# Renumbered blocks, Gram products that alternate row halves, and a W stage in groups of two chunk pairs

**Profiler page.** How to read it: one execution, slowest core, us unless ns; L and a number is a source line. 1 busy time by engine, 2 the same in 40 slices (tenths; PEclk the granted TensorE clock), 3 DMA queues, 4 the chain that set the end, 5 groups by cost and what they waited for, 6 DMA issues and landing times.

```text
span 669.1 us, 10767 instructions; the slowest of 8 cores (666.3 to 669.1 us)
## 1 busy us (share of the span) xinstructions
PE 613.0 (92%) x4055; PEld 522.9 (78%) x4055; DVE 458.8 (69%) x858; ACT 313.6 (47%) x595; POOL 215.9 (32%) x163
## 2 busy tenths in 40 slices
PE   0669799999987899999999999999999899999997
PEld 0558578888875778787888778787887799999996
DVE  3499998892578766886678667775552357777775
ACT  4511212122465767486666857483642273333331
POOL 0043542120046443351425343442100043444431
PEclk9959899999997799999999999999999998888887
DMA  8987089955500001000100001000205199999400
GB/s 246 335 288 218 23 227 305 306 208 189 157 1 1 8 1 64 2 9 1 64 1 1 1 1 64 1 1 1 97 1 189 59 306 340 344 338 343 158 1 31
DMA packets 16690, 82.54 MB, mean 123 GB/s; under 512 B 1664, under 2 KB 2432, under 8 KB 13824
## 3 DMA queue, kind: packets, MB, share of 16 engines
q1 hardware_dynamic: 16640, 81.86, 37.5%
HBM read 81.33 MB, written 0.52 MB: 122 GB/s over the span
## 4 chain that ended last, share of the span: by engine, by line
PE 77%; DVE 11%; ACT 3%; DMA 3%; issue 2%; SPq 2%; POOL 1%; DVEq 0%; ACTq 0%
PE ps L1100 73%; DMA adat<-adaw 3%; DVE X L663 3%; PE ps L1182 2%; DVE X L667 2%; PE ps L1372 1%; DVE junk L643 1%; DVE sh L823 1%; SPq L259 1%; SPq L263 1%; POOL wlo L1021 0%; SPq L253 0%; SPq L269 0%; ACT L556 0%; POOL LO L1030 0%
## 5 line engine op out<-in xcount | busy, mean ns | idle before, releaser
L1100 PEld LDWEIGHTS ps<-h,slot 128*128 128x128 f32 x704 | 95.9, 217 | 3.5 <-issue 1.7
L1100 PE MATMUL ps<-h,slot 128*128 128x130 f32 x704 | 96.2, 303 | 1.5 <-DVE h L977 1.5
L1094 POOL TENSOR_TENSOR dlo<-slot,dhi 128x1024 fp32r<-128x1024 f32 x22 | 51.9, 2360 | 133.2 <-ACT dhi L596 133.2
L466 ACT ACTIVATE XR<-ps 128x512 fp32r<-128x512 f32 x144 | 78.9, 597 | 12.8 <-PE ps L1100 10.4
L643 DVE SCALAR_TENSOR_TENSOR junk<-adat,cond 128x1024 f32<-128x1024 f32 x40 | 66.9, 1672 | 14.4 <-DMA adat<-adaw 12.0
L861 DVE TENSOR_TENSOR Pm<-ps,con 128x256 fp32r<-128x256 f32 x80 | 33.7, 423 | 38.7 <-PE ps L1100 37.8
L1073 POOL TENSOR_TENSOR Tr<-Tr,con 128x256 fp32r<-128x256 f32 x32 | 23.3, 727 | 114.4 <-DVE Tr L873 114.4
L823 DVE SCALAR_TENSOR_TENSOR sh<-sh,pend,ps 64x64 f32<-64x64 f32 x128 | 35.7, 279 | 35.0 <-PE ps L1100 32.9
L1100 PE MATMUL ps<-XR,Pm 128*128 128x256 f32 (+1 forms) x320 | 55.8, 298 | 0.0
L1100 PE MATMUL ps<-HI,whi 128*128 128x512 f32 x144 | 46.9, 408 | 5.7 <-POOL LO L1030 5.3
L1005 DVE TENSOR_TENSOR alo<-gu,ahi 128x128 fp32r<-128x128 f32 x22 | 45.5, 2066 | 0.8
(11 more groups left out here) (235 smaller groups left out, 1376.0 us busy)
## 6 DMA issues: line engine op xcount, KB each, us to landing
slot<-wffn SPq DMA_DIRECT2D x22, 1536.0 KB, 21.4
adat<-adaw SPq DMA_DIRECT2D x40, 512.0 KB, 6.5
wring<-wown SPq DMA_DIRECT2D x5, 1024.0 KB, 6.2
wraw<-wpre SPq DMA_DIRECT2D x9, 512.0 KB, 5.7
X<-xF SPq DMA_DIRECT2D x4, 1024.0 KB, 11.9
adas<-adaw SPq DMA_DIRECT2D x8, 512.0 KB, 14.0
wo<-wout SPq DMA_DIRECT2D x4, 1024.0 KB, 5.7
con<-consts SPq DMA_DIRECT2D x1, 736.0 KB, 9.0
```

The lines of the kernel that those rows point to most:

```text
L466: act.activation(XR[:, 4 * g + 2 * b:4 * g + 2 * b + 2, :, :].rearrange("p a b c -> p (a b c)"), ps[:, 2 * g + b, :], ACT.Copy).then_inc(s ...
L1094: pool.tensor_tensor(dlo[:, f % 4, :], slots[f % RING][:, 2 * D:], dhi[:, f % 4, :].bitcast(F32), ALU.subtract).then_inc(sem("dlo"), 1)
L1100: return pe.matmul(dst, lhsT, rhs, start=start, stop=stop, skip_group_check=True)
```

**Starting point.**

| what | value |
|---|---|
| time, median of 3 | 672.55 us (672.22 to 673.61) |
| span of the profiled execution, slowest core | 669.1 us |
| spans of all cores | 666.3 to 669.1 us |
| PE busy | 613.0 us (92%) |
| DVE busy | 458.8 us (69%) |
| ACT busy | 313.6 us (47%) |
| POOL busy | 215.9 us (32%) |
| chain that ended last | PE 77%, DVE 11% |

**Task.**

```python
def step(state, inp):
    r_t, w_t, k_t, v_t, a_t, b_t = inp
    sa = jnp.einsum('bhvk,bhk->bhv', state, a_t)
    state = (state * w_t[:, :, None, :] + sa[..., None] * b_t[:, :, None, :]
             + v_t[..., None] * k_t[:, :, None, :])
    y_t = jnp.einsum('bhvk,bhk->bhv', state, r_t)
    return state, y_t
...
s0 = jnp.zeros((B, H, N, N), jnp.float32)
_, y = lax.scan(step, s0, (tm(r), tm(w), tm(k), tm(v), tm(a), tm(b)))
```

**Change tried.** Blocks were numbered 4 x head + chunk pair; now a function numbers them so that one pair of banks holds two chunk pairs of both heads. The Gram products come in two calls of four matmuls instead of four calls of two, and within a call the row half changes with every matmul. The W products come in two calls, each for two chunk pairs: first the products that write half of the partitions, for both, then those with Km. VectorE masks two banks in a row.

```diff
--- before.py
+++ after.py
@@ -226,6 +226,10 @@
         HALVES = (slice(0, CH), slice(CH, P))
 
         jv, hval = vec[:, V_JV:V_JV + NJ * J_N], vec[:, V_HVAL:V_HVAL + HALO]
+
+        def block_of(hh, cp):
+
+            return 4 * (cp // 2) + 2 * hh + cp % 2
 
         def unit(it):
             return it // 2, it % 2
@@ -892,25 +896,23 @@
                     squares_low(it + 1)
                 if begin:
                     within(0)
+                    within(1)
                 if it == 0:
                     own_mix(R_TILE + 3)
                     normed(0)
                 chain_s(it - 2, 6)
-                if begin:
-                    within(1)
-                if it == 0:
-                    normed(1)
                 if end:
                     fixed(0)
                 if it == 0:
-                    normed(2)
+                    normed(1)
                 if begin:
                     within(2)
+                    within(3)
+                if it == 0:
+                    normed(2)
                 if end:
                     fixed(1)
                 chain_s(it - 2, 7)
-                if begin:
-                    within(3)
                 if it == 0:
                     for e in range(QCH):
                         attended(e)
@@ -1341,29 +1343,34 @@
                         last = mm(ps[:, 4 + g, n * P:(n + 1) * P], Tr[pi % 2][:, q, :], Er[:, q, :], start=(n == 0))
                     last.then_inc(sem("fix_mm"), 1)
 
-                def w_mm(cp):
+                def w_mm(g):
 
                     pe.wait_ge(sem("xf"), pi * 2 + 2)
-                    need(pe, "wd", pi * NCP + cp - 1 if cp > 1 else 0)
-                    b = 4 + cp % 2
-                    for hh in range(2):
-                        mm(ps[HALVES[hh], b, 0:P], nat[pi % 2][:, cp, 1, HALVES[hh]], Xf[:, 4 * hh + cp, :])
-                    for hh in range(2):
-                        last = mm(ps[:, b, (1 + hh) * P:(2 + hh) * P], Km[pi % 2][:, 4 * hh + cp, :], Xf[:, 4 * hh + cp, :], start=False)
-                    last.then_inc(sem("wd_mm"), 1)
-
-                def am_mm(b):
-
-                    hh, r = b // 2, HALVES[b // 2]
+                    need(pe, "wd", pi * NCP + 2 if g else 0)
+                    for n in range(2):
+                        cp = 2 * g + n
+                        for hh in range(2):
+                            mm(ps[HALVES[hh], 4 + n, 0:P], nat[pi % 2][:, cp, 1, HALVES[hh]], Xf[:, block_of(hh, cp), :])
+                    for n in range(2):
+                        cp = 2 * g + n
+                        for hh in range(2):
+                            last = mm(ps[:, 4 + n, (1 + hh) * P:(2 + hh) * P], Km[pi % 2][:, block_of(hh, cp), :], Xf[:, block_of(hh, cp), :], start=False)
+                        last.then_inc(sem("wd_mm"), 1)
+
+                def am_mm(g):
+
                     pe.wait_ge(sem("scaled"), it * 3 + 3)
                     if end:
-                        pe.wait_ge(sem("tr"), pi * 2 + hh + 1)
+                        pe.wait_ge(sem("tr"), pi * 2 + g + 1)
                     else:
-                        pe.wait_ge(sem("s_ev"), QCH - 1 + hh)
+                        pe.wait_ge(sem("s_ev"), QCH - 1 + g)
                     for n in range(2):
-                        cp = 2 * (b % 2) + n
-                        last = mm(ps[:, b, n * 256:(n + 1) * 256], ar[r, cp * P:(cp + 1) * P], kb[r, 2 * cp:2 * cp + 2, :, :].rearrange("p c k t -> p (c k t)"), start=(n == 0))
-                    last.then_inc(sem("am_mm"), 1)
+                        cp = 2 * g + n
+                        for hh in range(2):
+                            r = HALVES[hh]
+                            last = mm(ps[:, 2 * g + hh, n * 256:(n + 1) * 256], ar[r, cp * P:(cp + 1) * P], kb[r, 2 * cp:2 * cp + 2, :, :].rearrange("p c k t -> p (c k t)"), start=(n == 0))
+                            if n:
+                                last.then_inc(sem("am_mm"), 1)
 
                 def lt_mm(g):
 
@@ -1466,25 +1473,21 @@
                     need(pe, "aro", 2 * (it // 2))
                     kk_sum(it + 1)
                 chain_s(it - 2, 6)
-                if begin:
-                    am_mm(1)
                 if not begin:
                     pe.wait_ge(sem("tr"), pi * 2 + 2)
                     out_tiles(0, OUT_A // 4)
                 if end:
                     fix(0)
-                chain_u(it - 2, 7)
                 if not begin:
                     out_tiles(OUT_A // 4, OUT_A // 2)
                 if begin:
-                    am_mm(2)
+                    am_mm(1)
+                chain_u(it - 2, 7)
                 if end:
                     fix(1)
                 chain_s(it - 2, 7)
                 if not begin:
                     out_tiles(OUT_A // 2, OUT_A)
-                if begin:
-                    am_mm(3)
                 if it == 0:
 
                     pe.wait_ge(sem("own_mixed"), NOWN - G_TILE)
@@ -1502,13 +1505,11 @@
                     turn(it, 0)
                 if end:
                     w_mm(0)
-                    w_mm(1)
                 if begin:
                     lt_mm(1)
                     turn(it, 1)
                 if end:
-                    w_mm(2)
-                    w_mm(3)
+                    w_mm(1)
                 if not begin:
                     break
                 for g in range(2):
```

**Forecast.** The prediction took TensorE to bound the kernel where the change acts, with VectorE close behind. From 672.55 us it took 9.1 us for seven middle units and added 1.0 us for unit 0: 664.5 us, range 659.5 to 670.0 us.

**Effect.** The kernel now needs 0.82% more time.

The changed kernel took 678.65 us in the median, the kernel before 672.14 us in the same comparison. The ratio is 1.0082 (95% interval 1.0051 to 1.0113): slower by 0.8%, where 664.5 us had been forecast. The profiled execution took 675.57 us, with spans of 670.2 to 673.8 us.

What follows compares the result with a forecast made beforehand.

Steps and rivals of the forecast that it cites:

- Overlap of the Gram products: Gram products on TensorE, alternating row halves: about 138 ns a pass of 256 columns, 4.24 to about 2.2 us a unit.
- Grouping of the W products: W stage on TensorE: fewer changes of shape give perhaps 0.2 us a unit, of which 0.1 us enters the sum.
- Passes 2, 4 and 6: Treated like all seven middle units: W starts about 1.2 us earlier, plus 0.1 us from W, 1.3 us a unit.
- Passes 3, 5 and 7, with a Y product: Given the same gain as every middle unit, 1.3 us each, with W waiting for the second correction.
- The seven together: Seven middle units at 1.3 us each: 9.1 us gained.
- The first round of the loop, ahead of pass 1: Unit 0: two masks ahead of the last softmax scaling cost 1 us, taken back from the gain.
- The other side: Gram passes do not overlap, later second correction costs 0.3 us in seven units, unit 0 1 us: 675.7 us; slower, chance 0.09.

**Why the prediction was wrong.**

**Main cause.** The change makes TensorE faster in the head of each pass, one round of the loop over `it`. VectorE cannot follow, TensorE has to wait, and after waits of about 2 us the chip mostly halved its clock for a while (granted clock 0.50 in place of 1.00). From the first correction product of pass 1 to that of pass 8 every core took 256.0 us before and 257.4 to 260.3 us after. On the slowest core of the profiled execution the lower clock cost 1.57 us in pass 1, 3.07 in pass 3, 3.01 in pass 5 and 2.74 in pass 7, against the same passes of the changed code where the clock stayed up: 33.37 and 38.36 us for passes 1 and 7 on other cores of this execution, and 37.90 us for pass 5 on one core of another chip, taken for pass 3 as well, since the two were equally long before. That is 10.4 us on this core. Taken off core by core in the same way, the slowest would have a span of 666.0 us (an estimate) where it was 673.8 us, under the 669.1 us of the kernel before. Filling the waits with 62 products of no use, and nothing else, gave 0.9974 of the kernel before; on the same chip a kernel with the changed kernel's timeline and clock took 1.0072. On cores 0 to 3 the clock then fell in 5 of the 12 passes that had had the wait of 2.03 us, instead of 11. The 5 are not explained: no wait over 0.9 us was left ahead of any of them.

**Overlap of the Gram products: right in size, wrong in what brings it.** The prediction scaled it from the attention scores, which alternate row halves, to 138 ns a pass of 256 columns and 2.2 us in each pass of the loop. Measured: eight passes in 1.07 us, 134 ns each, down from 265 ns. But it credited the alternation. With all products of one half issued ahead of those of the other, the eight passes took 1.07 us as well; only a product of full height between the halves brought it to 2.38 us. The renumbering, which puts both heads into one call, did it all.

**Grouping of the W products: under-sized.** I gave it 0.2 us on TensorE and 0.1 us in the sum. From the first W product to the turn of the third chunk pair it took 4.82 us before and 4.13 us after at full clock: 0.7 us. It was not run alone.

**Passes 2, 4 and 6: the wait right, the size by luck.** The prediction followed VectorE's queue, found that W must wait for the second correction behind two masks, and gave 1.3 us a pass: W 1.2 us earlier, and 0.1 us from its grouping. These passes fell by 1.47 us each, and TensorE waited 1.00 us ahead of the W products, as foreseen. But W started only 0.88 us earlier (10.96 us into the pass, 11.84 before), because the correction ended 10.9 us into the pass and not at the 10.65 us of the prediction, and the W stage gave 0.7 us. Two misses of the sum nearly cancel. The Trainium skill (TensorEngine Tiling, PSUM Bottleneck) says that after tiling speeds up TensorE, emptying PSUM may become the limit. The trace agrees: at the head of a pass VectorE, which masks the Gram banks out of PSUM, is busy 13.03 of 14.00 us.

**Passes 3, 5 and 7, with a Y product: the first step that failed.** The prediction used one picture for all seven passes. In these three TensorE meets the Y product, the part of the output that comes from the finished states, before W, and it waits for the last state step, which the change puts behind both masks and the second correction. TensorE waited 2.03 us there; before, that wait did not exist, since the third mask was followed at once by correction and state step. Even at full clock passes 3 and 5 take 37.9 us against 38.3 us before, 0.4 us gained instead of 1.3, and pass 7 takes 38.36 us against 38.27 us. Pass 1, which has no Y product, gained 1.07 us at full clock. The seven together gain 6.2 us at full clock, where 9.1 us had been forecast.

**The clock: the step that turned the sign, and that was missing.** The prediction counted a wait only as its own length. Through the middle of the kernel before, from 236 to 502 us, TensorE waited 1.8 us in all and its granted clock was 1.00; the forecast had no term for losing that. After the wait of 2.03 us it was 0.50 for 6.8 us, and pass 3 took 40.97 us where 37.9 us is its length at full clock. The Trainium skill (TensorE: Matmul & The Clock Gate, What's actually happening) describes the lower clock as the default state, which activity releases. By that rule idle time costs more than it lasts, and the trace agrees: 2.03 us of idle cost 2.03 and then about 3 us more.

**Order on VectorE: shown.** With the last mask moved back behind the last state step, the wait was 0.94 us instead of 2.03 and the kernel took 650.44 us where the kernel before took 656.69 us, ratio 0.9909. So the idea of the change pays, by 0.9%, once one mask is put back; the change as made costs 0.8%. The clock still fell in 15 of the 24 passes with a Y product on the 8 cores there, against 22 in the changed kernel.

**The first round of the loop, ahead of pass 1.** The prediction took back 1 us because two masks now stand ahead of the last softmax scaling. From the first Gram product to the end of that round the slowest core took 39.31 us after and 38.36 us before, 0.95 us more; in the median of the eight cores it is 39.2 against 37.1 us. The clock is at 0.50 for part of it in both kernels. Five cores before and two after had it there for the same 13.65 us; they took 36.6 to 37.2 us before and 38.0 us after, so about 1 us or more is not the clock, and the 1 us taken back was about right.

**The other side.** The risk named was that the overlap would not come and a later correction would cost 0.3 us a pass, 675.7 us. The time went to that side, but by another road: the overlap came in full.

**What to carry to other kernels.**

Where one engine is always busy and the next is busy 87% of the time (VectorE 12.20 of 14.00 us here, TensorE 14.00), speeding up the first hands the path to the second; write down the second one's queue for every variant of the loop body, and keep each result that someone waits for ahead of work that nobody waits for yet. If the faster engine is TensorE, price a new wait at its length plus what the lower clock costs after it, here up to 3 us for 2 us of waiting, and look at the granted clock by stage before and after. Products on different row halves needed only to stand next to each other here to run together, with nothing of full height between them: eight passes in 1.07 us, and in 2.38 us with one such product between.

**What the runs showed of the hardware.**

- Two row halves run together even if issued one after the other: with four passes of one half ahead of four of the other, the two halves started 13 to 14 ns apart and all eight took 1.07 us. The Trainium skill (TensorE: Matmul & The Clock Gate, The mechanism) says that matmuls start strictly in program order. Here passes of one half start over 200 ns apart, so the measurement differs from that for matmuls on different halves.
- Whether a given wait (hole) of TensorE costs the clock is not fixed. In the changed kernel on another chip, a hole of 2.03 us in passes 3 and 5 was followed by 0.50 for 6.8 us in 15 of 16 cases and by no fall in one (40.68 and 37.90 us on the same core). With holes of 0.94 us, where the last mask stood behind the state step, pass 3 took 36.8 us on three cores and 38.3 to 38.4 us on the five others.
- TensorE can be given more work and the kernel gets faster: with 62 products of no use in the holes the ratio to the kernel before was 0.9974, and 1.0072 on the same chip for a kernel with the holes left open.
